# A hybrid Hyena and S5 block on one core: the order of the S5 rounds against the in-projection units

## The chip, the cores and the metric

The kernel runs on one core of a Trainium2 chip. The core has a matrix engine (TensorE, PE in the rows), a vector engine (VectorE, DVE), an engine for activation functions and copies (ScalarE, ACT), GpSimd (POOL) and SyncE (SP), which here only issues DMAs. Each engine runs its own instructions in the order in which they are written, and they meet through semaphores. The metric is the device time of one execution in microseconds.

## What is computed

One layer over 1024 latent tokens of width 1024, with 256 context tokens before them. After a modulated norm one projection `w_in` has 2048 columns: 1536 feed a Hyena branch, 512 feed an S5 branch, a complex diagonal state space model that is scanned forwards and backwards. Then an output projection, a mixture of 16 experts and a last norm. The parts that the change touches:

```python
z = h @ w_in[l]
u = z[..., HY_COLS:].astype(jnp.float32)
st_f, st_b = s5_states(u, *s5_par, init_f, init_b)     # scans, 32 groups of 64 complex states
y = jnp.concatenate([hyena_branch(z[..., :HY_COLS], ...),   # first step: a 3-tap convolution per row
                     s5_readout(u, st_f, st_b, *s5_out)], axis=-1)

def short_conv_rows(z, rows, w, b):
    ...
    y = p[:, :, :-2] * w[0] + p[:, :, 1:-1] * w[1] + p[:, :, 2:] * w[2] + b
```

## The kernel before

`build` runs seven stages, each ended by a barrier of all engines. The change lies in the second, `mix`: it normalises and turns the tokens, multiplies them with `w_in`, does the three taps of the Hyena convolution and runs the whole S5 branch between these products.

**Units.** The 2048 columns of `w_in` are 16 chunks of 128. A unit is one chunk by one span of tokens, and `units` lists 36 of them: units 0 to 11 are the S5 columns (four chunks by context and two halves of the latent tokens), units 12 to 35 the Hyena columns (twelve chunks by two halves). TensorE makes `product(i)`, 24 matmuls (L1023 to L1025: the weights and the tokens are split into a high and a low part, and three of the four partial products are kept), into one of four PSUM banks. From unit 12 on ACT then makes the middle tap (`middle`, L1145), and DVE adds the two others (`neighbours`, L1277 and L1278); for units 0 to 11 DVE copies (`inputs`, L1288). `unit(i)` on DVE also holds the low part of a weight tile (`low_part`, L1268) and, in units 15 to 22, a scaled copy of turned channels (`keep`, L1295). A product waits for the unit four places before it.

**Weights.** A chunk's weights come by one DMA of 512 KB (L911) into one of three buffers. SP issues it when the last product of the chunk three before is done; from unit 13 on that is at each odd i. ACT makes the high part (`high_part`, L1129) at the even i behind it, right after `middle(i)`; DVE makes the low part in `unit(i)` of that even i, and the chunk's first product stands four places on.

**S5 rounds.** The 32 groups of S5 are taken in eight rounds of four; round q starts at i = 8+3q, one in every three units. On TensorE `states(q)` follows product 8+3q: the chunk inputs are multiplied by tables, as four blocks through two PSUM banks (L1056, L1058, L1059), so the third block waits until ACT has copied the first (L1170, L1171). ACT does, at that i, `middle(i)`, then `high_part` if i is even, then `sines` for a later round (L1158, L1160, rounds 3 to 7), and then the four copies. DVE does `turn_in(q)` (six products by cosines and sines), `scans(q)` (two, L1348 and L1349) and `turn_back(q)` (six, L1355 to L1360). TensorE then makes `outputs(q)`, 20 matmuls (L1071 to L1074), each of which may show as several rows. `angles` (L1315 to L1321) and `factors` on DVE prepare later rounds, between units 8+3q+2 and 8+3q+3.

**Where outputs stand.** `output_at` maps a place i to the round whose outputs are made there. TensorE, ACT and SP all read it. On TensorE `outputs(q)` follows product i and `states` of that place, ahead of the turns; on ACT the copy out of PSUM (L1177) follows what that place has otherwise; on SP three groups of issues follow that place's weights and tables: `chunk_inputs(q+3)` (8 DMAs, L945, for q up to 4), `out_tables(q+1)` (one L936 and 16 L939, for q up to 6) and `put_outputs(q)` (8, L950). The first two wait for `outputs(q)` on TensorE, the last for ACT's copy.

**SP's queue.** SP walks the same list of places and issues, at each i: a chunk's weights, stores of S5 inputs, the tables of the next states (L928), the groups of `output_at`, and stores of finished Hyena columns (`x1` L990, `x2` L994).

Of the kernel before, what the change touches and what calls it, by code (L numbers as in the profile page):

```python
# [828 lines left out]
def mix(k):  # L829
# [3 lines left out]
    NQ, A = 8, 2  # L833
    C, G = 2 * A, 2 * A
    chunks = [12, 13, 14, 15, 4, 5, 6, 7, 8, 9, 10, 11, 0, 1, 2, 3]
    NCT = len(chunks)
    units = [(n, s) for s in (2, 0, 1) for n in range(3)] + [(3, s) for s in (2, 0, 1)] + [(n, s) for n in range(4, NCT) for s in range(2)]
    last_unit = [max(i for i, (x, _) in enumerate(units) if x == n) for n in range(NCT)]
    ends = {i: n for n, i in enumerate(last_unit)}
    ready = {2: 2, 0: 6, 1: NT}  # L840
# [3 lines left out]
    turn_unit = {m: i for i in turns for m in turns[i]}  # L844
    states_done = {i: sum(s <= i for s in state_at) for i in range(len(units))}
    turns_done = {q: sum(turn_unit[m] < i for m in turn_unit) for i, q in state_at.items()}
    output_at = {13 + 3 * q: q for q in range(NQ)}

    xin = k.at(176, 4 * NX).rearrange("p (s n) -> p s n", s=NX)
    xn = k.at(36, 8).rearrange("p (s n) -> p s n", s=2)  # L850
# [47 lines left out]
    with nc.Block() as block:  # L898
# [344 lines left out]
        def _(dve):  # L1243
# [22 lines left out]
            def low_part(n):  # L1266
                dve.wait_ge(whi, n + 1)
                tt(wlow[n % NW], wraw[n % NW], whigh[n % NW].bitcast(F32), ALU.subtract).then_inc(wlo, 1)  # L1268

            def neighbours(i):  # L1270
                n, s = units[i]
                c = chunks[n]
                dve.wait_ge(mid, i - 11)
                z = ps[:, i % 4, :].rearrange("p (r t) -> p r t", t=GRID)
                o = z_t[:, n % NZ, 512 * s:512 * s + 512].rearrange("p (r t) -> p r t", t=GRID)
                r0 = ROWS["conv"][0]
                link(nc.vector.scalar_tensor_tensor(o[:, :, 1:GRID], z[:, :, 0:GRID - 1], k.cols[:, r0 + c:r0 + c + 1], o[:, :, 1:GRID], ALU.mult, ALU.add))  # L1277
                nc.vector.scalar_tensor_tensor(o[:, :, 0:GRID - 1], z[:, :, 1:GRID], k.cols[:, r0 + 24 + c:r0 + 25 + c], o[:, :, 0:GRID - 1], ALU.mult, ALU.add).then_inc(conv, 1)  # L1278

            def inputs(i):  # L1280
                n, s = units[i]
                dve.wait_ge(mm, i + 1)
                if n == 3:
                    dve.wait_ge(uout[1], 16)
                o = ubuf[ubuf_of[n]].rearrange("p (s k) -> p s k", s=T)
                size = spans[s].stop - spans[s].start
                k0 = CCH + 64 * s if s < 2 else 0
                nc.vector.tensor_copy(o[:, :, k0:k0 + size // T], ps[:, i % 4, 0:size].rearrange("p (k s) -> p k s", s=T).rearrange("p k s -> p s k")).then_inc(conv, 1)  # L1288

            def keep(m):  # L1290
                q, r = divmod(m, 2)
                dve.wait_ge(vtr, m + 1)
                if q >= 2:
                    dve.wait_ge(x1o[q - 2], 16)
                tt(x1_out[:, q % 2, 4 * r:4 * r + 4, :], ps[:, turn_bank(m), :].rearrange("p (j c) -> p j c", j=4),  # L1295
                   k.inv_row[:, q * P:(q + 1) * P].unsqueeze(1).to_broadcast([P, 4, P]), ALU.mult).then_inc(vev, 1)

            def unit(i):
                if i < 12:
                    inputs(i)  # L1300
                else:
                    neighbours(i)
                if i - 1 in ends and ends[i - 1] + NW < NCT:
                    low_part(ends[i - 1] + NW)
                for m in turns.get(i, []):
                    if m < 8:
                        keep(m)

            def angles(q):
                cos, sin = cs[q % 4]  # L1310
                if q == 3:
                    dve.wait_ge(uout[2], 16)
                for d in range(2):
                    cols = slice(d * PAIRS + A * q, d * PAIRS + A * q + A)
                    link(tt(sin[:, A * d:A * d + A, :], bcast(k.tau8[:, cols], [P, A, CH]), k.steps[:, NEXP:NEXP + CH].unsqueeze(1).to_broadcast([P, A, CH]), ALU.mult))  # L1315
                link(ts(turn_t, sin, ROUND, ROUND, ALU.add, ALU.subtract))
                link(tt(sin, sin, turn_t, ALU.subtract))
                ts(cos, sin, 0.25, None, ALU.add).then_inc(angs, 1)
                dve.wait_ge(angs, q + 1)
                link(ts(turn_t, cos, ROUND, ROUND, ALU.add, ALU.subtract))  # L1320
                tt(cos, cos, turn_t, ALU.subtract).then_inc(angc, 1)  # L1321
                dve.wait_ge(angc, q + 1)

            def factors(q):
                for d in range(2):
                    cols = slice(d * PAIRS + A * q, d * PAIRS + A * q + A)
                    link(nc.vector.tensor_copy(dec[:, A * d:A * d + A, :], bcast(k.r8[:, cols], [P, A, CH])))
                link(nc.vector.memset(dec[:, :, 0:1], 0.0))

            def turn_in(q):  # L1330
                cos, sin = cs[q % 4]
                (bre, bim), (t1, t2) = bu[q % 2], t12[q % 2]
                dve.wait_ge(sins, 2 * q + 2)
                dve.wait_ge(sev, C * (q + 1))
                if q >= 2:
                    dve.wait_ge(omm, q - 1)
                if q == 1:
                    dve.wait_ge(mm, last_unit[2] + 2)
                tt(t1, bre, cos, ALU.mult)
                tt(t3, bim, sin, ALU.mult)  # L1340
                tt(t2, bim, cos, ALU.mult)
                link(tt(t4, bre, sin, ALU.mult))
                tt(t1, t1, t3, ALU.add)
                link(tt(t2, t2, t4, ALU.subtract))

            def scans(q):
                (bre, bim), (t1, t2) = bu[q % 2], t12[q % 2]
                nc.vector.tensor_tensor_scan(flat(bre), flat(dec), flat(t1), 0.0, ALU.mult, ALU.add)  # L1348
                nc.vector.tensor_tensor_scan(flat(bim), flat(dec), flat(t2), 0.0, ALU.mult, ALU.add).then_inc(scand, 1)  # L1349
                dve.wait_ge(scand, q + 1)  # L1350

            def turn_back(q):
                cos, sin = cs[q % 4]
                (bre, bim), (t1, t2) = bu[q % 2], t12[q % 2]
                tt(t1, bre, cos, ALU.mult)  # L1355
                tt(t3, bim, sin, ALU.mult)
                tt(t2, bre, sin, ALU.mult)
                link(tt(t4, bim, cos, ALU.mult))
                tt(t1, t1, t3, ALU.subtract)
                tt(t2, t2, t4, ALU.add).then_inc(std, 1)  # L1360
# [37 lines left out]
            for q in range(NQ):  # L1398
                i = 8 + 3 * q
                turn_in(q)  # L1400
                unit(i + 1)
                scans(q)
                turn_back(q)
                unit(i + 2)
                if q + 3 < NQ:
                    angles(q + 3)
                if q + 1 < NQ:
                    factors(q + 1)
                unit(i + 3)
# [683 lines left out]
def build(nc, ins, consts, out, until=99):  # L2093
    with ExitStack() as ctx:
        k = Core(nc, ctx, ins, consts, out)
        k.x2v = k.at(140, 32).rearrange("p (m n) -> p m n", m=8)
        k.weights = Weights(k)
        stages = [lambda: prepare(k), lambda: mix(k), lambda: long_conv(k, 0), lambda: long_conv(k, 1), lambda: output_and_route(k), lambda: experts(k), lambda: finish(k)]
        for s in stages[:until]:
            s()  # L2100
            k.end_stage()
# [27 lines left out]
```

## Time and profile before

| what | us |
|---|---|
| median of 3 runs | 2707.84 |
| lowest and highest run | 2702.01, 2716.38 |
| the profiled execution, its own time | 2701.51 |
| its span | 2699.7 |
| TensorE busy with matmuls, whole span | 2415.7 (89%) |
| DVE busy, whole span | 1913.7 (71%) |
| ACT busy, whole span | 1319.6 (49%) |

A profile is one execution. Busy time is the time in which an engine works on an instruction; idle time ahead of an instruction is given with what ended it, as `[5.09 <-ACT ...]`. TensorE's granted clock stands as a share of its full 2.4 GHz. The mix stage lies between about 260 and 627 us of the span; the S5 rounds begin at 375 us. Most of the rest of the span is the experts' stage, which the change does not touch.

### The profile page before, as it was taken

Reading aid. Unit: us, or ns where it says so; the run is one execution under the profiler, and the core shown is the slowest. Engines: PE = TensorE matmul, PEld = TensorE weight load, DVE = VectorE, ACT = ScalarE, POOL = GpSimd, SP = SyncE. Lnnn points to the kernel's source line nnn. Section 1 sums busy time; section 2 is a strip of 40 time slices with the busy share of each in tenths; the row PEclk is TensorE's granted clock in tenths of the full one; section 3 lists DMA queues with packets and bytes.
Section 4 is the critical chain, followed back from the end, with each engine's and each line's share of the span. In section 5 each row is a group of like instructions: output and inputs, shape, how many; then the busy total and the mean of one; then the engine's idle time right before and its main releaser. Section 6 shows DMA issues by size and latency. Waiting matters only on the chain. (4 is left out here: it accounts for less than half of the span.)

```text
span 2699.7 us, 28225 instructions
## 1 busy us (share of the span) xinstructions
PE 2415.7 (89%) x11074; PEld 1814.5 (67%) x11074; DVE 1913.7 (71%) x1399; ACT 1319.6 (49%) x801; POOL 361.6 (13%) x190
## 2 busy tenths in 40 slices
PE   7998479999787679299999999999999999999994
PEld 2334467784333358288888888888888888888883
DVE  5754367864344254788888888888888888888885
ACT  2111422221000221276767767676776777767673
POOL 0532210000000110002102201210220221021010
PEclk9999789999898889599999999999999999999997
DMA  7553333435051512599999999999999999999994
GB/s 263 205 205 144 101 108 97 134 89 202 20 197 67 203 47 90 201 350 369 376 377 372 377 371 375 367 376 374 373 378 370 381 369 377 370 370 377 371 369 180
DMA packets 197744, 724.83 MB, mean 268 GB/s; under 512 B 13858, under 2 KB 59842, under 8 KB 176629
## 3 DMA queue, kind: packets, MB, share of 16 engines
q1 hardware_dynamic: 190862, 698.22, 68.5%
q0 software_dynamic: 5184, 20.97, 2.9%
q10 hardware_dynamic: 1640, 4.85, 0.5%
q8 instruction: 38, 0.62, 0.1%
q14 instruction: 20, 0.16, 0.0%
HBM read 676.83 MB, written 47.17 MB: 268 GB/s over the span
## 5 line engine op out<-in xcount | busy, mean ns | idle before, releaser
L2017 DVE TENSOR_TENSOR w_low<-w_raw,w_high 128x4096 fp32r<-128x4096 f32 (+2 forms) x288 | 1163.8, 4064 | 93.9 <-ACT w_high L1982 93.9
L1982 ACT ACTIVATE w_high<-w_raw 128x4096 fp32r<-128x4096 f32 (+2 forms) x288 | 964.3, 3349 | 470.7 <-PE psum L1952 260.0
L1950 PE MATMUL psum<-w_high,x_high 128*128 128x512 f32 (+1 forms) x1536 | 577.8, 376 | 20.0 <-DVE w_low L2017 17.5
L1951 PE MATMUL psum<-w_low,x_high 128*128 128x512 f32 (+1 forms) x1536 | 573.3, 373 | 0.0
L1952 PE MATMUL psum<-w_high,x_low 128*128 128x512 f32 (+1 forms) x1536 | 571.6, 372 | 0.0
L1950 PEld LDWEIGHTS psum<-w_high,x_high 128*128 128x128 f32 x1536 | 290.0, 189 | 80.8 <-DVE w_low L2017 25.1
L1952 PEld LDWEIGHTS psum<-w_high,x_low 128*128 128x128 f32 x1536 | 289.1, 188 | 52.1
L1951 PEld LDWEIGHTS psum<-w_low,x_high 128*128 128x128 f32 x1536 | 289.6, 189 | 49.4
L1963 PE MATMUL psum<-w_high,a_high 128*128 128x512 f32 x704 | 220.8, 395 | 0.0
L1963 PE MATMUL psum<-w_low,a_high 128*128 128x512 f32 x704 | 217.3, 390 | 0.0
L1963 PE MATMUL psum<-w_high,a_low 128*128 128x512 f32 x704 | 217.1, 389 | 0.0
L1907 POOL TENSOR_TENSOR arena<-arena 1x1 f32<-1x1 f32 x15 | 63.2, 4216 | 1088.4 <-DVE arena L2044 1088.4
L1963 PEld LDWEIGHTS psum<-w_high,a_low 128*128 128x128 f32 x704 | 132.2, 188 | 28.1
L1963 PEld LDWEIGHTS psum<-w_low,a_high 128*128 128x128 f32 x704 | 132.2, 188 | 28.0
L1963 PEld LDWEIGHTS psum<-w_high,a_high 128*128 128x128 f32 x704 | 128.8, 188 | 24.0
L1471 PE MATMUL psum<-arena 128*128 128x512 f32 x256 | 115.0, 612 | 28.0 <-DVE arena L1509 28.0
L1456 PE MATMUL psum<-arena 128*128 128x512 f32 x256 | 116.4, 617 | 8.8 <-DMA arena<-const_dft_signal 6.5
L424 PE MATMUL psum<-arena 128*128 128x512 f32 x256 | 115.0, 604 | 7.3 <-DVE arena L677 3.4
L1023 PE MATMUL psum<-p_xhigh,p_whigh 128*128 128x512 f32 x256 | 103.5, 404 | 10.8 <-POOL p_xlow L1238 8.4
L1471 PEld LDWEIGHTS psum<-arena 128*128 128x128 f32 x256 | 50.3, 197 | 92.7 <-issue 63.1
L1636 POOL TENSOR_TENSOR g_wlow<-arena,g_whigh 128x1024 fp32r<-128x1024 f32 x8 | 21.5, 2721 | 601.8 <-ACT g_whigh L1587 558.4
L1024 PE MATMUL psum<-p_xlow,p_whigh 128*128 128x512 f32 x256 | 100.9, 394 | 0.0
(328 smaller groups left out, 2730.6 us busy)
## 6 DMA issues: line engine op xcount, KB each, us to landing
w_raw<-in_ex_w_down SPq DMA_DIRECT2D x80, 2048.0 KB, 9.7
w_raw<-in_ex_w_gate SPq DMA_DIRECT2D x64, 2048.0 KB, 9.7
w_raw<-in_ex_w_up SPq DMA_DIRECT2D x64, 2048.0 KB, 10.2
w_raw<-in_ex_w_gate SPq DMA_DIRECT2D x32, 1536.0 KB, 10.6
w_raw<-in_ex_w_up SPq DMA_DIRECT2D x32, 1536.0 KB, 7.7
arena<-in_mod_w SPq DMA_DIRECT2D x24, 1024.0 KB, 6.9
w_raw<-in_ex_w_down SPq DMA_DIRECT2D x16, 1024.0 KB, 8.6
arena<-const_dft_filter SPq DMA_DIRECT2D x8, 1024.0 KB, 6.6
```

Source lines behind the costliest of these rows:

```text
L424: last = nc.tensor.matmul(ps[:, mat, :], m[:, mat, kk, :], sd[:, mat // 2, 4 * (mat % 2) + kk, :], start=kk == 0, stop=kk == 3)
L1023: nc.tensor.matmul(o, whigh[n % NW][:, kk], high[:, kk, t], start=kk == 0, stop=False)
L1024: nc.tensor.matmul(o, whigh[n % NW][:, kk], low[:, kk, t], start=False, stop=False)
L1456: last = nc.tensor.matmul(ps[:, 4 * (f % 2) + mat, :], m[:, mat, kk, :], k.v[:, 4 * (mat % 2) + kk, :], start=kk == 0, stop=kk == 3)
L1471: last = nc.tensor.matmul(ps[:, n % 4, :], a, b, start=cs + kk == 0, stop=cs == 1 and kk == 3)
L1907: nc.gpsimd.tensor_tensor(spare, spare, spare, ALU.add).then_inc(spared, 1)
L1950: nc.tensor.matmul(o, xt_h[:, x], h[:, f], start=kk == 0, stop=False)
L1951: nc.tensor.matmul(o, xt_h[:, x], l[:, f], start=False, stop=False)
L1952: last = nc.tensor.matmul(o, xt_l[:, x], h[:, f], start=False, stop=kk == KD - 1)
L1963: last = nc.tensor.matmul(ps[:, 6 + half, :], x[:, a], m[:, i * D + half * 512:i * D + (half + 1) * 512], start=f == 0 and first, stop=f = ...
L1982: nc.scalar.activation(high[n % NHI][:, 0:w], raw[n % NS][:, 0:w], ACT.Copy).then_inc(hi_done, 1)
L2017: nc.vector.tensor_tensor(low[n % NS][:, 0:w], raw[n % NS][:, 0:w], high[n % NHI][:, 0:w].bitcast(F32), ALU.subtract).then_inc(lo_done, 1)
```

## The change

The places of the outputs move one unit ahead, from 13, 16, ..., 34 to 12, 15, ..., 33. On DVE the unit that stood between `turn_in` and `scans` comes behind `turn_back`.

```diff
-    output_at = {13 + 3 * q: q for q in range(NQ)}
+    output_at = {12 + 3 * q: q for q in range(NQ)}
...
                 turn_in(q)
-                unit(i + 1)
                 scans(q)
                 turn_back(q)
+                unit(i + 1)
                 unit(i + 2)
```

On SP, in the first rounds, before (`p_wraw` are the three weight buffers; `scratch_u` gives chunk inputs, `scratch_s_in` the tables of states, `scratch_s_out` and `scratch_s_local` those of outputs, `scratch_y` takes outputs):

```order
L945 DMA arena<-scratch_u 16x4x160 x8
L928 DMA arena<-scratch_s_in 128x4x256
L911 DMA p_wraw_1592<-in_w_in 128x8x128
L945 DMA arena<-scratch_u 16x4x160 x8
L936 DMA arena<-scratch_s_out 128x4x256
L939 DMA arena<-scratch_s_local 16x2x128 x16
L950 DMA scratch_y<-arena 16x4x128 x8
L928 DMA arena<-scratch_s_in 128x4x256
L911 DMA p_wraw_1593<-in_w_in 128x8x128
```

and after:

```order
L945 DMA arena<-scratch_u 16x4x160 x8
L928 DMA arena<-scratch_s_in 128x4x256
L945 DMA arena<-scratch_u 16x4x160 x8
L936 DMA arena<-scratch_s_out 128x4x256
L939 DMA arena<-scratch_s_local 16x2x128 x16
L950 DMA scratch_y<-arena 16x4x128 x8
L911 DMA p_wraw_1592<-in_w_in 128x8x128
L928 DMA arena<-scratch_s_in 128x4x256
L911 DMA p_wraw_1593<-in_w_in 128x8x128
```

The load of chunk 7's weights into `p_wraw_1592` stood ahead of the 33 issues of round 0's outputs and now stands behind them.

On ACT, at the places 12 to 14, before (`p_whigh` are the high parts; L1177 is the copy of outputs, L1170 and L1171 the first copy of states of round 2):

```order
L1129 ACTIVATE p_whigh_1597<-p_wraw_1591 128x1024
L1145 ACTIVATE arena<-psum,arena 128x512
L1177 ACTIVATE arena<-psum 128x2x2x128
L1145 ACTIVATE arena<-psum,arena 128x512
L1129 ACTIVATE p_whigh_1598<-p_wraw_1592 128x1024
L1158 ACTIVATE arena<-arena 128x640
L1160 ACTIVATE arena<-arena 128x640
L1170 ACTIVATE arena<-psum 128x160
L1171 ACTIVATE arena<-psum 128x160
```

and after:

```order
L1129 ACTIVATE p_whigh_1597<-p_wraw_1591 128x1024
L1177 ACTIVATE arena<-psum 128x2x2x128
L1145 ACTIVATE arena<-psum,arena 128x512 x2
L1129 ACTIVATE p_whigh_1598<-p_wraw_1592 128x1024
L1158 ACTIVATE arena<-arena 128x640
L1160 ACTIVATE arena<-arena 128x640
L1170 ACTIVATE arena<-psum 128x160
L1171 ACTIVATE arena<-psum 128x160
```

The copy of outputs moved ahead of the middle tap of unit 13; what stands between the high part of `p_wraw_1592` and the copies of states is as it was.

## Rows read from the trace of the kernel before

**Rows 1.** Busy time by stretch: length, busy us (instructions) by engine, granted clock, DMA.
```profile
411.20:621.40 210.20, 201.72 (x1215) 167.10 (x1214) 149.38 (x202) 51.08 (x102) 0.00 (x0) 1.00 0.38 103
```
**Rows 2.** Waits, 404 to 626 us: who waited for whom, sum us, times, longest.
```profile
DVE arena L1277 <- ACT arena L1145: 40.2, 14, 11.9
...
ACT p_whigh L1129 <- DMA p_wraw<-in_w_in: 11.9, 4, 4.3
...
PE psum L1058 <- ACT arena L1171: 7.7, 5, 2.2
```
**Rows 3.** SP's issues in order of time: start us, length, line, transfer, count.
```profile
422.52 3.59 SPq L945 DMA_DIRECT2D arena<-scratch_u  x8
...
435.23 3.71 SPq L950 DMA_DIRECT2D scratch_y<-arena  x8
...
466.97 0.43 SPq L911 DMA_DIRECT2D p_wraw<-in_w_in  x1
...
479.81 3.62 SPq L945 DMA_DIRECT2D arena<-scratch_u  x8
...
491.73 4.17 SPq L950 DMA_DIRECT2D scratch_y<-arena  x8
...
525.54 0.42 SPq L994 DMA_DIRECT2D scratch_x<-arena  x1
526.01 0.43 SPq L911 DMA_DIRECT2D p_wraw<-in_w_in  x1
...
537.05 3.60 SPq L945 DMA_DIRECT2D arena<-scratch_u  x8
...
548.93 3.87 SPq L950 DMA_DIRECT2D scratch_y<-arena  x8
```
**Rows 4.** ACT in order of time: middle taps (L1145), high parts (L1129), sines (L1158, L1160).
```profile
411.27 0.78 ACT L1145 ACTIVATE arena<-psum,arena 128x512 f32<-128x512 f32 x1 [6.36 <-PE psum L1025]
...
416.71 0.78 ACT L1145 ACTIVATE arena<-psum,arena 128x512 f32<-128x512 f32 x1 [3.71 <-PE psum L1025]
...
428.87 1.04 ACT L1129 ACTIVATE p_whigh<-p_wraw 128x1024 fp32r<-128x1024 f32 x1
...
457.31 0.78 ACT L1145 ACTIVATE arena<-psum,arena 128x512 f32<-128x512 f32 x1 [5.56 <-PE psum L1025]
...
458.61 0.72 ACT L1160 ACTIVATE arena<-arena 128x640 f32<-128x640 f32 x1
...
468.05 0.78 ACT L1145 ACTIVATE arena<-psum,arena 128x512 f32<-128x512 f32 x1 [5.67 <-PE psum L1025]
470.98 1.06 ACT L1129 ACTIVATE p_whigh<-p_wraw 128x1024 fp32r<-128x1024 f32 x1 [2.16 <-DMA p_wraw<-in_w_in]
474.00 0.78 ACT L1145 ACTIVATE arena<-psum,arena 128x512 f32<-128x512 f32 x1 [1.96 <-PE psum L1025]
...
486.65 1.04 ACT L1129 ACTIVATE p_whigh<-p_wraw 128x1024 fp32r<-128x1024 f32 x1
...
530.93 1.06 ACT L1129 ACTIVATE p_whigh<-p_wraw 128x1024 fp32r<-128x1024 f32 x1 [4.35 <-DMA p_wraw<-in_w_in]
...
543.40 1.04 ACT L1129 ACTIVATE p_whigh<-p_wraw 128x1024 fp32r<-128x1024 f32 x1
```
**Rows 5.** The weight tile `p_wraw`, 370 to 640 us: its DMAs' landing times.
```profile
DMA to landing us min/median/max: 3.8/5.3/7.4
```
**Rows 6.** Busy time by stretch, columns as in group 1: behind two waits within states.
```profile
395.65:400.74 5.09, 0.00 (x1) 0.00 (x1) 4.71 (x11) 1.91 (x5) 0.00 (x0) 0.93 0.34 97
400.74:411.23 10.49, 10.49 (x57) 8.91 (x58) 4.96 (x7) 1.33 (x6) 0.00 (x0) 0.71 0.45 145
431.60:439.34 7.74, 7.74 (x58) 6.60 (x59) 4.71 (x7) 1.33 (x6) 0.00 (x0) 1.00 0.26 49
```
**Rows 7.** DVE in order of time: unit 16 and the last angles of round 5.
```profile
449.74 0.73 DVE L1277 SCALAR_TENSOR_TENSOR arena<-psum,arena 128x504 f32<-128x504 f32 x1
...
456.39 0.83 DVE L1321 TENSOR_TENSOR arena<-arena 128x640 f32<-128x640 f32 x1
```

## The prediction

> **What bounds the kernel now.** I read the waits of the stretch in which the change lies first (the S5 rounds, 404 to 626 us of a span of 2699.7 us), then its busy time, then the queues of SyncE (SP), ScalarE (ACT) and VectorE (DVE) in order of time.
>
> TensorE is the bound of this stretch. From 411.2 to 621.4 us its matmuls are busy 201.72 of 210.20 us, at full granted clock [rows 1]. So 8.5 us is all that any better order could take out of the stretch while TensorE's work stays the same. Nearly all of that idle time is one wait: 7.7 us in five pieces, the longest 2.2, in which TensorE stands inside `states(q)` because ACT has not yet copied the first of the four state blocks out of PSUM [rows 2]. No row has TensorE waiting for the S5 steps on DVE (`turn_in`, `scans`, `turn_back`). DVE does wait, 40.2 us for taps whose first part ACT writes, some of it between `turn_in` and `scans` [rows 2]. That is idle time of an engine off the path.
>
> **The DVE part of the change** takes unit 9+3q from between `turn_in` and `scans` to behind `turn_back`. No instruction is added. The unit comes later by two scans and six products, and `turn_back` is done sooner by the unit and its wait. Who waits for the unit? Products wait for the unit four places before theirs, a whole round; `low_part` is wanted four places later; the turn of the place behind wants the unit's `keep`, and this one has the least to spare, though a product and `outputs(q-1)` now lie between. With that cover gone it would be a wait of one unit, two taps of 0.73 us [rows 7] and the copy, in each of three rounds; I cost the move at nothing. Who waits for `turn_back`? Only `outputs(q)`, which stands behind the next round's states and at least one more product. So the sooner end is worth nothing either.
>
> **The outputs part** has the larger reach, since `output_at` sets three queues. On TensorE and ACT it only swaps places: `outputs(q)` then runs behind product 12+3q, its work unchanged. On SP it moves a whole run of DMA issues: `chunk_inputs(q+3)` (8), `out_tables(q+1)` (17) and `put_outputs(q)` (8), 33 issues that start when `outputs(q)` has ended. Weight loads are issued at odd places of the unit list (13, 15, 17, ...). Before, the run stood at 13, 16, 19, ...: at the odd ones behind that place's weights, at the even ones ahead of the next place's. After, it stands at 12, 15, 18, ..., so the late weights change from places 17, 23, 29 to 13, 19, 25.
>
> What does it cost to be late? In the trace of before ACT waits 11.9 us in four pieces for weights [rows 2]. The run at place 16 ends and the weights go out at 466.97 us; ACT, which wants them behind product 18, waits for the DMA until 470.98 [rows 3, 4]. The same at place 23, until 530.93 [rows 3, 4]. There no state block is waiting: the three odd ones of before are wanted by ACT at places 18, 24 and 30, while states are at 8, 11, 14, 17, 20, 23, 26, 29. The three of after are wanted at 14, 20 and 26, and those are places of `states`. There ACT makes the high part of the weights, then the sines, and only then copies states; TensorE stands behind it. Each of these waits goes straight to the path.
>
> Their size, each worked out from the rows of before and told on its clock:
>
> - *States 2.* The run began at 422.52 behind product 13; it begins one product sooner, and products lie 416.71 - 411.27 = 5.44 apart, so at 417.08 [rows 3, 4]. It lasts 435.23 + 3.71 - 422.52 = 16.42, to 433.50 [rows 3]. The weights go out directly behind it, and as at 466.97 the high part starts 4.01 after them, at 437.5; before it started at 428.87 [rows 3, 4]. TensorE's work up to there is the same in sum, so the wait is longer by **8.65**.
> - *States 4.* Here a product with a turn lies 474.00 - 468.05 = 5.95 apart [rows 4]. The run begins at 479.81 - 5.95 = 473.86, lasts 491.73 + 4.17 - 479.81 = 16.09, to 489.95, and the high part starts at 493.95 in place of 486.65 [rows 3, 4]: **7.3**.
> - *States 6.* The run begins at 537.05 - 5.44 = 531.61 and lasts 548.93 + 3.87 - 537.05 = 15.75; then one store of `x2` as at 525.54 (0.47), then the weights, with 4.92 to ACT's start as at 526.01 [rows 3, 4]. That is 552.75 in place of 543.40 [rows 4]: **9.35**.
>
> Sum 25.3 us. From issue to landing the eleven weight tiles took 3.8 to 7.4 us [rows 5]; I take 4.0 and 4.9, the two loads that stood behind a run in the same way. All at 3.8 would be about 1.5 less in sum, all at 7.4 some 9 more.
>
> **The clock.** TensorE then idles some 10 us at a time. Behind an idle time of 5.09 us within states 1, up to 400.74, the last state blocks and the next product took 10.49 us at a mean granted clock of 0.71, that is partly at 1.2 GHz; the same work after the 2.2 us wait took 7.74 us at 1.00, that is 2.4 GHz [rows 2, 6]. The difference is 2.75; three times **8.25**. The ends are nothing, if the clock does not fall, and some 4 each. The page "TensorE: Matmul & The Clock Gate" of the Trainium skill (section Terms) puts the loss at the throttled time times the missing share of the clock; a mean of 0.71 over 10.49 us is 6.1 us at half clock, so by it 3.0 each, 9.1 in sum in place of 8.25. I keep the measured difference.
>
> **A smaller wait.** `unit(16)` now has `outputs(1)` ahead of its product, not behind it, and DVE makes the angles for round 5 behind that unit. Before, DVE took 449.74 to 457.22 from the unit's start to the last angle [rows 7]. After, it can start when ACT's first tap is written (0.78 behind its start [rows 4]), so the angle is ready 8.26 after the start of ACT's tap 16. ACT would want it 5.95 (a product with a turn) + (458.61 - 457.31) = 7.25 after [rows 4]. States 3 wait about 1.0 longer; the same in states 5. **2.0**; the ends are 0 and 4. In the other rounds with angles it is hidden, since DVE has no `low_part` there or ACT is held longer by the weights.
>
> **The sum.** 25.3 + 8.25 + 2.0 = 35.6 us. All of it lies in the mix stage, whose end is a barrier, so nothing later takes it back. The profiled execution took 2701.5 us by its own time, 1.8 above its span and 6.3 below the median of 2707.84. 2701.5 + 35.6 is 2737.1; the median with the same addition is 2743.4. I take the middle, **2740**.
>
> **The rivals.**
>
> *SP keeps up (not slower).* The high part is wanted 428.87 - 417.08 = 11.8 us after `outputs(0)`. With 4.0 to land, the weights are in time if the run takes no more than 7.8 us; then no wait grows but the 2.0, and the time is 2703.5. For it speaks that no DMA is added, only their order changes. Against it: SP took 16.42, 16.09 and 15.75 us for its runs of 33, about 0.5 us an issue, and twice ACT was held behind one [rows 3, 4]. The page "DMA: Bandwidth & Descriptors" of the Trainium skill (section Issuing engines are not separate DMA queues) says that the sequencer's time to start a DMA is usually small beside the DMA itself. By that rule this rival would hold; these rows speak against the rule here. Chance 0.07.
>
> *TensorE was held by the S5 chain after all (faster).* If the waits in `states` were shortened by DVE's sooner end, all of the 8.5 us could go: 2693.0. Against it: the waits name ACT's copies, and what stands ahead of those on ACT is the high part and the sines, not `turn_back` [rows 2]. Chance 0.03.
>
> *Part of the wait only.* The weights land in time at one of the three places, or the clock stays up in all: between 2701.5 + 16 and 2701.5 + 27, say 2717 to 2729. For it speaks only that the landing times spread [rows 5]. Chance 0.08.
>
> **How the numbers follow.** The forecast has 0.82. Its low end is the three waits at the quickest landing with no loss of clock and no smaller wait, on the profiled run, 2701.5 + 24 = 2725.5; for some of the partial case I go to 2724. The high end is 25.3 + 9 + 8.25 + 2 = 45 on the median, 2753; the range is 2724 to 2753. About 0.5% is what a measurement of this kernel can tell from no change, that is 13.5 us, so slower begins at 2721. Slower is the forecast and 0.06 of the partial case, 0.88; same the rest of that case, SP keeping up and most of the second rival, which even whole lies under 0.5%, 0.10; faster 0.02.
>
> **What would show it.** In the profile after: ACT's high-part line waits for the DMA at three places right ahead of a state copy, 7 to 9 us each, and no longer at the places of before; TensorE's wait in `states` for ACT rises from 7.7 to some 35 us, with the granted clock down behind each of the three; on SP the three weight loads go out directly behind a run of 33 issues. The scans directly follow `turn_in` and nobody on TensorE is the sooner for it. I am wrong if the high parts at places 14, 20 and 26 start without a wait, if SP's run is much under 16 us, or if TensorE waits for `keep` in a turn, which I costed at nothing.

## The result and the profile after

The changed kernel takes 2737.14 us in the median of its four runs (2734.74 to 2746.37), against 2705.78 us in the median of four runs of the kernel before (the 2707.84 us ahead of the prediction is the median of the first three of them). The ratio is 1.0116, with a 95% interval from 1.0078 to 1.0153: 31.4 us slower. Beside the later experiments a second set of four runs gave 2739.08 us against 2706.95, ratio 1.0122 (1.0094 to 1.0151).

| what | before, us | after, us |
|---|---|---|
| span of the profiled execution | 2699.7 | 2735.3 |
| end of product 11 to end of product 35 (the rounds) | 394.36 to 621.42 | 398.73 to 662.39 |
| length of that stretch | 227.06 | 263.66 |
| TensorE in `states`, waiting for ACT, from round 1 on | 5.1 + 7.7 | 40.1 |

The rounds are 36.6 us longer. The spans differ by 35.6; the part ahead of the rounds came 4.4 us later and the part behind them took 5.4 less, in code that is the same.

Waits of the changed kernel from 404 to 670 us (who waited for whom: sum, times, longest), to set beside [rows 2]:

```profile
DVE arena L1277 <- ACT arena L1145: 54.6, 13, 10.5
...
PE psum L1058 <- ACT arena L1171: 40.1, 6, 11.3
...
ACT p_whigh L1129 <- DMA p_wraw<-in_w_in: 24.8, 3, 10.3
...
ACT arena L1160 <- DVE arena L1321: 2.0, 3, 0.7
```

The second row is the loss. This window also holds the 5.1 us of round 1, which in before ended ahead of it [rows 6]; without that it is 35.0 where before had 7.7 [rows 2]. The third row is as long as in before twice over, but in three pieces and at other places. SP and ACT show which. SP's issues of the changed kernel:

```profile
421.42 3.59 SPq L945 DMA_DIRECT2D arena<-scratch_u  x8
...
433.28 3.71 SPq L950 DMA_DIRECT2D scratch_y<-arena  x8
437.04 0.43 SPq L911 DMA_DIRECT2D p_wraw<-in_w_in  x1
...
490.66 3.59 SPq L945 DMA_DIRECT2D arena<-scratch_u  x8
...
502.53 3.70 SPq L950 DMA_DIRECT2D scratch_y<-arena  x8
506.28 0.43 SPq L911 DMA_DIRECT2D p_wraw<-in_w_in  x1
...
559.51 4.51 SPq L945 DMA_DIRECT2D arena<-scratch_u  x8
...
572.29 3.70 SPq L950 DMA_DIRECT2D scratch_y<-arena  x8
576.03 0.43 SPq L994 DMA_DIRECT2D scratch_x<-arena  x1
576.80 0.39 SPq L911 DMA_DIRECT2D p_wraw<-in_w_in  x1
```

and ACT's high parts of those three tiles, with what ended the idle time ahead of them, and the sines of round 5:

```profile
440.93 1.06 ACT L1129 ACTIVATE p_whigh<-p_wraw 128x1024 fp32r<-128x1024 f32 x1 [7.62 <-DMA p_wraw<-in_w_in]
...
472.58 0.74 ACT L1158 ACTIVATE arena<-arena 128x640 f32<-128x640 f32 x1 [0.21 <-DVE arena L1318]
473.97 0.74 ACT L1160 ACTIVATE arena<-arena 128x640 f32<-128x640 f32 x1 [0.65 <-DVE arena L1321]
...
510.44 1.06 ACT L1129 ACTIVATE p_whigh<-p_wraw 128x1024 fp32r<-128x1024 f32 x1 [6.87 <-DMA p_wraw<-in_w_in]
...
581.69 1.06 ACT L1129 ACTIVATE p_whigh<-p_wraw 128x1024 fp32r<-128x1024 f32 x1 [10.29 <-DMA p_wraw<-in_w_in]
```

Each of the three weight loads leaves SP directly behind a run of 33 issues (and one store, the third time), and ACT takes it up 3.9 to 4.9 us after it is issued, as at the harmless places of before [rows 3, 4]. TensorE's first matmul behind each of its waits from round 2 on, first in the kernel before:

```profile
431.60 0.30 PE L1058 MATMUL psum<-arena 128*64 128x32 f32 x2 [2.16 <-ACT arena L1171]
...
459.78 0.30 PE L1058 MATMUL psum<-arena 128*64 128x32 f32 x2 [1.22 <-ACT arena L1171]
...
489.38 0.30 PE L1058 MATMUL psum<-arena 128*64 128x32 f32 x2 [2.16 <-ACT arena L1171]
...
518.04 0.30 PE L1058 MATMUL psum<-arena 128*64 128x32 f32 x2 [1.22 <-ACT arena L1171]
...
544.88 0.30 PE L1058 MATMUL psum<-arena 128*64 128x32 f32 x2 [0.91 <-ACT arena L1171]
```

and in the changed kernel, behind the three waits for weights and the first of the two for sines:

```profile
443.67 0.42 PE L1058 MATMUL psum<-arena 128*64 128x32 f32 x2 [9.89 <-ACT arena L1171]
...
475.14 0.30 PE L1058 MATMUL psum<-arena 128*64 128x32 f32 x2 [2.30 <-ACT arena L1171]
...
513.18 0.42 PE L1058 MATMUL psum<-arena 128*64 128x32 f32 x2 [9.14 <-ACT arena L1171]
...
583.18 0.42 PE L1058 MATMUL psum<-arena 128*64 128x32 f32 x2 [11.31 <-ACT arena L1171]
```

What TensorE did from there to the end of the next product, by stretches (columns as in [rows 1], the granted clock third from the end):

```profile
443.67:453.62 9.95, 9.95 (x58) 8.51 (x58) 5.61 (x7) 1.33 (x6) 0.00 (x0) 0.75 0.16 54
513.18:522.99 9.81, 9.81 (x62) 8.50 (x62) 5.38 (x8) 1.33 (x6) 0.00 (x0) 0.81 0.17 55
583.18:593.37 10.19, 10.19 (x58) 8.67 (x58) 6.68 (x8) 1.33 (x6) 0.00 (x0) 0.73 0.29 103
475.14:484.81 9.67, 9.66 (x62) 8.33 (x62) 6.68 (x10) 1.33 (x6) 0.00 (x0) 0.82 0.62 176
544.52:553.66 9.14, 9.14 (x58) 8.00 (x58) 6.15 (x9) 1.33 (x6) 0.00 (x0) 0.83 0.83 227
```

The same work at full clock in before took 7.74 us at states 2 [rows 6], and at states 3 to 6, with a turn in it at states 3 and 4:

```profile
459.78:468.00 8.22, 8.22 (x62) 7.06 (x63) 5.18 (x7) 1.33 (x6) 0.00 (x0) 1.00 0.26 51
489.38:497.60 8.22, 8.22 (x62) 7.07 (x63) 6.95 (x9) 1.33 (x6) 0.00 (x0) 1.00 0.31 62
518.04:525.77 7.73, 7.73 (x57) 6.60 (x58) 4.59 (x6) 1.33 (x6) 0.00 (x0) 1.00 0.26 50
544.88:552.63 7.75, 7.75 (x57) 6.59 (x58) 5.96 (x8) 1.33 (x6) 0.00 (x0) 1.00 0.26 48
```

The first three stretches of the changed kernel are behind the waits for weights (states 2, 4 and 6); the lower clock cost 2.2, 1.6 and 2.4 us there. The last two are behind the longer waits for sines (states 3 and 5).

### The profile page after: what moved, and what is told of

The parts are those of the page before. It is cut to its first block and busy times, and to the rows that moved or that the text cites. A ratio compares the mean times of both kernels' runs of the same rounds, so it can differ in the third digit from the quotient of the medians.

```text
span 2735.3 us, 28218 instructions
## 1 busy us (share of the span) xinstructions
PE 2422.7 (89%) x11074; PEld 1821.8 (67%) x11074; DVE 1915.7 (70%) x1399; ACT 1319.9 (48%) x801; POOL 362.6 (13%) x190
## 6 DMA issues: line engine op xcount, KB each, us to landing
w_raw<-in_ex_w_gate SPq DMA_DIRECT2D x32, 1536.0 KB, 10.4
```

## The experiments

The theory: weights that stand behind the outputs' issues in SP's queue hold ACT's high part, and with it the copies of states for which TensorE waits. The rivals: the new order on DVE costs it; the sooner outputs on TensorE and ACT cost it by themselves. The kernel before, run again beside them, gave medians between 2706.95 and 2707.66 us. All medians, and the length of the rounds (end of product 11 to end of product 35) in each profiled execution; it was 227.06 us in before and 263.66 in the changed kernel:

| kernel | us | ratio to before, 95% | rounds, us |
|---|---|---|---|
| e1, f2: outputs moved, DVE as before | 2746.82, 2746.11 | 1.0150 (1.0132 to 1.0168), 1.0145 (1.0115 to 1.0175) | 268.60, 268.32 |
| e2: DVE's order alone | 2707.50 | 1.0002 (0.9991 to 1.0013) | 228.86 |
| e3: changed, SP's groups at the old places | 2713.85 | 1.0018 (1.0004 to 1.0031) | 233.75 |
| f3: as e3, DVE's order as before | 2715.67 | 1.0035 (1.0018 to 1.0052) | 236.78 |
| e4: before, with late weights | 2753.68 | 1.0169 (1.0147 to 1.0191) | 273.69 |
| e5: changed, stores behind the weights | 2729.32 | 1.0082 (1.0065 to 1.0099) | 248.55 |
| f1: changed, again | 2739.08 | 1.0122 (1.0094 to 1.0151) | 263.61 |
| e6: changed, states copied first | 2703.77 | 0.9990 (0.9978 to 1.0002) | 225.14 |
| e7: before, states copied first | 2689.19 | 0.9927 (0.9914 to 0.9941) | 211.94 |
| f4: as e6, SP's groups at the old places | 2687.96 | 0.9931 (0.9909 to 0.9953) | 212.88 |

The ratios and their intervals come from the single runs and lie up to 0.0006 off the quotients of the medians.

**Each half alone.** First only the outputs:

```diff
-    output_at = {13 + 3 * q: q for q in range(NQ)}
+    output_at = {12 + 3 * q: q for q in range(NQ)}
```

> Only the places of the outputs move one unit ahead (12, 15, ...); DVE keeps its old order, with the unit between turn_in and scans. Theory (weights queued behind the 33 issues on SP hold ACT's high part and with it the copies of states): the whole loss stays, about +31 us, ratio 1.010 to 1.013, with three waits of ACT for weights of 7 to 10 us. Rival 1 (the new DVE order costs it): about the time of before, within 3 us. Rival 2 (outputs sooner on TensorE and ACT cost it by themselves): +31 us as well; the run with SP's place kept tells that apart.

Then only DVE's order:

```diff
                 turn_in(q)
-                unit(i + 1)
                 scans(q)
                 turn_back(q)
+                unit(i + 1)
```

> Only DVE's order changes (the unit behind turn_back); the outputs stay at 13, 16, .... Theory: no change, within 3 us of before, ratio 0.999 to 1.001; the S5 steps end sooner on DVE and nobody on TensorE is the sooner for it. Rival 1 (DVE's order costs it): +25 to +31 us. The hope behind the change (the S5 chain held TensorE): up to 8.5 us less.

The outputs alone carry the loss, 39.5 us, and more than the whole change; DVE's order alone is nothing, with an interval of about 0.1% to either side. So the first rival falls. That DVE's order, worth nothing alone, takes some 8 us off where the outputs are moved, was not expected; it is taken up below.

**SP alone put back.** The changed kernel, where SP walks the groups of the outputs one place later, as before:

```diff
-                if i in output_at:
-                    q = output_at[i]
+                if i - 1 in output_at:
+                    q = output_at[i - 1]
                     if q + 3 < NQ:
                         chunk_inputs(q + 3)
```

> The changed kernel, but SP issues its three groups of the outputs at the old places 13, 16, ...; TensorE, ACT and DVE are as in the changed kernel. Theory: the waits for weights at places 14, 20 and 26 are gone; what is left are the waits for the sines of rounds 5 and 6 or 7 with their loss of clock, so +2 to +6 us, ratio 1.001 to 1.002. Rivals 1 and 2 (orders of the engines): the loss stays at about +31 us.

Of 31 to 32 us, 6.5 are left by the medians, 4.9 by the ratio. No high part waits for weights from 404 us on; TensorE's wait is in this row (the changed kernel: 40.1):

```profile
PE psum L1058 <- ACT arena L1171: 14.9, 6, 5.1
```

Less the 5.1 us of round 1 that is 9.8, two more than before [rows 2]: the two waits for the sines. The rest is the clock. These are the stretches behind those two waits (states 3 and 5) and behind the wait at states 4, which is 2.16 us long as in before:

```profile
467.12:476.78 9.66, 9.66 (x62) 8.37 (x62) 6.53 (x10) 1.33 (x6) 0.00 (x0) 0.82 0.62 176
498.17:507.84 9.67, 9.67 (x62) 8.36 (x62) 6.71 (x10) 1.32 (x6) 0.00 (x0) 0.82 0.33 73
529.36:538.53 9.17, 9.17 (x58) 7.99 (x58) 6.18 (x9) 1.33 (x6) 0.00 (x0) 0.83 0.83 245
```

They are together 4.3 us longer than in before; with the 2.1 of waits that is 6.4 of the 6.7 us by which the rounds are longer. The orders of TensorE, ACT and DVE are the changed ones here, so they cost no more than this small rest, and the main part of the loss is not theirs.

**Late weights alone.** The kernel before, with three weight loads behind the issues of their place:

```diff
                 if i in ends and ends[i] + NW < NCT:
-                    weights(ends[i] + NW)
+                    if i not in (13, 19, 25):
+                        weights(ends[i] + NW)
...
                     put_outputs(q)
+                    if i in (13, 19, 25):
+                        weights(ends[i] + NW)
```

> The kernel before, but at places 13, 19 and 25 SP issues the weights behind the outputs' groups of that place in place of ahead of them. TensorE, ACT and DVE are untouched. Theory: the high parts at 14, 20 and 26 start where the run ends plus 4.0 us, that is 14.1, 13.4 and 13.5 us later than before by the rows of before; with some 2 us each for the clock +47 us, ratio 1.015 to 1.020. Rivals 1 and 2: no change.

It took 46.3 us more than before. ACT's waits at places 14, 20 and 26 (L1132 is L1129 of the other kernels):

```profile
450.65 1.06 ACT L1132 ACTIVATE p_whigh<-p_wraw 128x1024 fp32r<-128x1024 f32 x1 [13.35 <-DMA p_wraw<-in_w_in]
...
522.74 1.06 ACT L1132 ACTIVATE p_whigh<-p_wraw 128x1024 fp32r<-128x1024 f32 x1 [12.94 <-DMA p_wraw<-in_w_in]
...
595.65 1.06 ACT L1132 ACTIVATE p_whigh<-p_wraw 128x1024 fp32r<-128x1024 f32 x1 [13.48 <-DMA p_wraw<-in_w_in]
```

So the place of three issues in SP's queue is enough by itself, with every other order as before, and the price follows the length of the wait: TensorE's three waits in `states` are there 15.62, 15.21 and 14.50 us long.

**A shorter run.** The changed kernel with the eight stores one place later, behind that place's weights:

```diff
                         out_tables(q + 1)
-                    put_outputs(q)
+                if i - 1 in output_at:
+                    put_outputs(output_at[i - 1])
```

> The changed kernel, but SP issues the 8 stores of a round's outputs one place later, behind that place's weights, so the run ahead of the late weights is 25 issues and not 33. Theory: each of the three waits for weights is shorter by the 3.75 us that the stores took on SP, in sum 11 us less than the changed kernel: about +20 us over before, ratio 1.006 to 1.009, and the waits 3 to 6.5 us in place of 6.9 to 10.3. Rivals (the engines' orders): as the changed kernel, ratio 1.0116.

The loss is 21.7 us. SP at the first of the three places, and ACT's waits there and at the last:

```profile
418.78 3.59 SPq L945 DMA_DIRECT2D arena<-scratch_u  x8
422.41 0.53 SPq L936 DMA_DIRECT2D arena<-scratch_s_out  x1
422.98 7.62 SPq L939 DMA_DIRECT2D arena<-scratch_s_local  x16
430.64 0.43 SPq L911 DMA_DIRECT2D p_wraw<-in_w_in  x1
```

```profile
434.82 1.06 ACT L1130 ACTIVATE p_whigh<-p_wraw 128x1024 fp32r<-128x1024 f32 x1 [4.15 <-DMA p_wraw<-in_w_in]
...
565.87 1.06 ACT L1130 ACTIVATE p_whigh<-p_wraw 128x1024 fp32r<-128x1024 f32 x1 [6.24 <-DMA p_wraw<-in_w_in]
```

They are 3.5 and 4.0 us shorter than in the changed kernel, about what eight issues take. It is the issuing that costs: the run's 25 issues are back to back.

**States first.** ACT copies states right behind the middle tap, from round 1 on; in the changed kernel and in the kernel before.

```diff
+                if i in state_at and i > 8:
+                    states(state_at[i])
                 if i - 1 in ends and ends[i - 1] + NW < NCT:
                     high_part(ends[i - 1] + NW)
...
                     sines(3 + (i - 11) // 3)
-                if i in state_at:
+                if i in state_at and i <= 8:
                     states(state_at[i])
```

> The changed kernel, but from round 1 on ACT copies the states right behind the middle tap, ahead of the high part of the weights and the sines. SP's late weights stay as they are. Theory: ACT still waits for weights at places 14, 20 and 26, but TensorE no longer does: the three waits, the two for sines and the loss of clock go, and also the 7.7 us and the 5.1 us (round 1) of before with the 2.75 us of clock behind the latter. Some 10 to 14 us under before, ratio 0.995 to 0.997, and within 4 us of the next kernel. Rivals (the engines' orders of the change cost it by themselves): some 30 us above the next kernel.

> The kernel before with the same edit on ACT: states copied ahead of the high part and the sines from round 1 on. Theory: TensorE's waits in states from round 1 on shrink from 7.7 + 5.1 us to about 2 us in sum and the 2.75 us of clock behind round 1's go: 12 to 14 us under before, ratio 0.995 to 0.996. If the waits were filled by something else that is late next (DVE's copies of turned channels, angles), nothing, ratio 1.000.

The kernel before gains 18.5 us by it, 0.73%, more than expected. In its profile no matmul of `states` waits for ACT any more, and the rounds take 211.94 us, from 403.65 to 615.59, in place of 227.06. The 15.1 us are, within half a microsecond, the 7.7 and the 5.1 of waits and the 2.75 of clock behind the latter [rows 2, 6]. The other 3.4 us of the medians these runs do not settle.

The changed kernel gains some 35 us by it, but stays 14.6 above the kernel before with the same edit, where I had expected less than 4. TensorE's waits from 404 to 626 us, and DVE's and ACT's behind the late weights:

```profile
DVE p_wlow L1270 <- ACT p_whigh L1129: 23.4, 3, 10.5
...
ACT p_whigh L1129 <- DMA p_wraw<-in_w_in: 17.9, 3, 7.9
...
PE psum L1035 <- DVE arena L1280: 11.0, 3, 5.4
```

Its late weights did not stop mattering, they found the next taker: DVE makes the low part in the unit ahead of `turn_in`, so the whole S5 round and the taps behind it are late, and TensorE waits for taps at the turns (L1035), 5.4 and 3.6 us besides the 2.0 at the stage's end that every kernel has. Its rounds are 13.2 us longer than those of the kernel before with that edit: 9.0 are these two waits, and in the 10.0 and 9.3 us behind them the granted clock was 0.79 and 0.82 in the mean, where the other kernel held 1.00 throughout; that fits the rest. To tell this from the sooner outputs, the same kernel with SP's groups at the old places:

> The changed orders on TensorE and DVE, SP's groups at their old places, and ACT copies states ahead of the high part and the sines. Theory: what the changed kernel with that ACT order lost against the kernel before with it, some 15 us, were low parts held by late weights, behind which DVE's taps and then TensorE's turns of places 16 and 19 or 22 waited; with the weights in time this is gone: within 4 us of the kernel before with that ACT order, ratio 0.992 to 0.994. Rival (the sooner outputs cost the turns by themselves): ratio 0.997 to 1.000.

It is level with the kernel before with that edit, 0.9931 and 0.9927. With weights in time and states copied first, the changed orders on the engines cost nothing and bring nothing.

**DVE's order once more.** The changed kernel and the outputs alone side by side, and the outputs alone with SP's groups at the old places:

> The changed kernel once more, beside the next one on the same chip. Ratio 1.010 to 1.015, with three waits of ACT for weights.

> The outputs moved, DVE's order as before, beside the changed kernel. Theory from the first run of it: where the copies of states come late, DVE stands at the unit between turn_in and scans until the next product and its first tap are done, so the S5 steps and with them unit 16 or 22 and the angles of rounds 5 and 7 end later; states 3 and 5 wait 3.85 us in place of 2.30. Some 3 to 9 us above the changed kernel. Rival: a chance difference of the clock; then within 2 us of it.

> The outputs moved on TensorE and ACT only, SP's groups at their old places, DVE's order as before. Theory: with no late copy of states DVE does not stand long at that unit, so DVE's order is worth nothing here: as the kernel with both engine orders and SP's place kept, ratio 1.000 to 1.003. Rival (DVE's order is worth some 8 us whenever the outputs come sooner): ratio 1.004 to 1.006.

The outputs alone were again 7.0 us above the changed kernel, and all their runs (2741.54 to 2748.89) above all of the changed one's beside them (2737.93 to 2740.94); their rounds are 4.7 us longer. States 3 and 5 wait 3.85 us in place of 2.30 in both executions. But the cause that I gave, late copies of states, is not all of it: they wait 3.85 us in f3 too, where no weights are late. In f3 DVE stands inside that unit, ahead of the scans; in e3 the scans of that round are done before it, and it does not wait (f3's row, then e3's):

```profile
445.98 0.69 DVE L1295 TENSOR_TENSOR arena<-psum,arena 128x512 f32<-128x512 f32 x1 [4.09 <-PE psum L1035]
```

```profile
454.08 0.68 DVE L1295 TENSOR_TENSOR arena<-psum,arena 128x512 f32<-128x512 f32 x1
```

`keep` waits for a turn on TensorE, and `outputs(q-1)` now stands ahead of that turn. With the unit between `turn_in` and `scans`, the whole round on DVE waits with it, the angles come later, and so do the sines ahead of the copies of states. So DVE's part of the change repairs something that the outputs' part breaks; that is shown by the rows. How much of the time it is worth where no weights are late is not settled: f3's rounds are 3.0 us longer than e3's, but the ratios are 1.0035 and 1.0018, with intervals that overlap, and f3 fell between what I had set for the theory and for its rival.

## Why the prediction was right

I had 2740 us, from 2724 to 2753, slower with 0.88. It came to 2737.1. Point by point:

- **SP's runs.** Foretold 16.42, 16.09 and 15.75 us; they took 15.57, 15.57 and 16.48 (from the first L945 to the end of the last L950). From issue to ACT's start I took 4.01, 4.01 and 4.92; it took 3.89, 4.16 and 4.89.
- **The three waits.** Foretold 25.3 us longer in sum. TensorE waited 9.89, 9.14 and 11.31, and in before 2.16, 2.16 and 0.91 at the same places; that is 25.1. One by one it is 7.7, 7.0 and 10.4 for 8.65, 7.3 and 9.35: the sizes were within about 1 us, and that the sum is off by only 0.2 is luck. e3 and e4 show that the place of these loads on SP makes the waits.
- **The wait for the sines.** Foretold 1.0 in each of two rounds, 2.0; 2.30 in place of 1.22 twice, 2.2. The place was right: round 5's sines wait for DVE's angles on ACT. The size holds only with DVE's part of the change: the outputs alone wait 3.85 twice.
- **The clock.** This term was right in sum only. I had 2.75 behind each of three waits, 8.25. It was 2.2, 1.6 and 2.4, together 6.2. But the clock also fell behind the two waits of 2.30 us, where I had none: 9.67 for 8.22 us in before, and 9.14 for 7.73, together 2.9. That the missing term and the three that were too large come out near each other is luck. The sum of all, 25.1 + 2.2 + 6.2 + 2.9 = 36.4, is the 36.6 us of the rounds; I had 35.6.
- **The 8.5 us** that I took for all that a better order could give were counted from 411.2 us on, behind the wait of round 1 and its loss of clock. e7 took 15.1 us out of the rounds.
- **DVE's move** at nothing: right alone (e2), but it is not nothing beside the outputs' move. I had looked for who waits for the unit and for `turn_back`, and not for what the unit itself waits for in its new neighbourhood; the error did not show because the change holds both.
- **From profile to median.** The addition fits the profiled executions (35.6 us of span). The medians differ by 31.4 and 32.1, since the profiled execution of before, 2701.51 us, was faster than all four of its runs. That is why the time came out at the lower of the two sums that I had set beside each other. With single executions some 5 us apart for other reasons (the last section), a sum that fits within 1 us is in part luck.

The first rival needed a run of at most 7.8 us on SP; the shorter run of e5 still held ACT. By the rule of the Trainium skill that I weighed there ("DMA: Bandwidth & Descriptors", Issuing engines are not separate DMA queues) the issues would not have counted. The rows decide against using it for a whole run: one of these 16 KB loads took 0.48 us to issue (16 in 7.62 us) and 1.8 us, the median in both kernels, from issue to landing, but 33 issues in a row held SP for 15.6 to 16.5 us.

On the clock, the Trainium skill's "TensorE: Matmul & The Clock Gate" (Terms) would give as an estimate, from the mean clocks of 0.75, 0.81 and 0.73, half-clock time times one half: 2.5, 1.9 and 2.8 us. The measured 2.2, 1.6 and 2.4 agree within 0.4 us, a little lower, as in [rows 6].

## What to carry to other kernels

A table that says where a step stands may be read by more than one engine: follow the move through every queue, the one that only issues DMAs too, and ask what now stands behind it and who wants that next. A load that is late matters by what stands behind its taker: in before, loads behind a run of issues held ACT for 2.2 to 4.4 us at places 18, 24 and 30, and TensorE did not wait; in the changed kernel such loads cost TensorE 7 to 10 us each at 14, 20 and 26. Put the copy for which the bound engine waits ahead of work that is wanted later: copying states first made the kernel before 0.73% faster (0.59% to 0.86%), and it and f4, level with each other, are the fastest of all that were tried.

## What was not expected of the hardware

The clock does not fall behind every wait of the same length. In before the granted clock stayed at 1.00 behind a wait of 2.16 us within states [rows 6]; in e2, whose TensorE order is the same, it fell behind both waits of 2.16 us, at states 2 and 4 (0.82 and 0.83 in the mean to the end of the next product). TensorE's row at states 4, and the stretch behind it (columns as in [rows 1]):

```profile
494.64 0.41 PE L1058 MATMUL psum<-arena 128*64 128x32 f32 x2 [2.16 <-ACT arena L1171]
```

```profile
494.64:498.26 3.62, 3.62 (x33) 3.31 (x33) 0.12 (x1) 0.84 (x4) 0.00 (x0) 0.53 0.26 40
```

0.53 is nearly the whole stretch at 1.2 GHz, where before took 2.06 us for the same blocks at states 4, at 1.00. Nor is it the longer wait that decides: in f3 the clock stayed up behind 2.90 us at states 4.

```profile
494.36 0.30 PE L1058 MATMUL psum<-arena 128*64 128x32 f32 x2 [2.90 <-ACT arena L1171]
```

```profile
494.36:502.58 8.22, 8.22 (x62) 7.07 (x62) 7.49 (x10) 1.33 (x6) 0.00 (x0) 1.00 0.24 47
```

The same shows ahead of the rounds, where nothing differs: from 281 to 342 us the mean granted clock was 0.81 in the profiled execution of before and 0.72 in that of after, and the rounds began 4.4 us later. A difference of some 5 us between two single executions of this kernel is therefore not by itself a difference between programs.
